# Scores, own key-query and state products over all 128 rows, value product by column halves, biases in the copies

## What was changed

The scores, the own key-query product and the product of queries and state ran over 64 rows per head, on the upper or lower half of the partitions. Now the key-side tile (`z_ak`, `k_own`, `state`) has a copy per head with zeros in the other half, and the matmul runs over all 128 rows. GpSimd writes the zeros; the copies and SiLU write only their half. The key mask of chunk 1 is one full-row matmul per key-value head ahead of the scores, where four one-row matmuls stood behind them, and the third chunk's scores come behind one more gate block. The state product takes 64 columns of M per head, and the two heads of a pair alternate between the upper and lower half of the output partitions; before it took 128 columns for each head and used half. The queries' products with the state come after all four heads. The bias of v is added in the copies of v and of the state, where a third matmul per head added it in the value product. The diff, cut to its core:

```diff
@@ -121,7 +121,9 @@
         Q_AT = ROWS_AT + 5 * ROW_BYTES
         Q_BYTES = ML_HEADS * E * 4
         C_AT = Q_AT + Q_BYTES
-        sb("arena", [P, (C_AT + 4 * Z * 4) // 4])
+        GATES_AT = C_AT + 4 * Z * 4
+        AK_AT = GATES_AT + NK * (LOW_ROWS + GATE_ROWS) * 4
+        sb("arena", [P, (AK_AT + KV_HEADS * W * 4) // 4])
 
         def at(offset, name, shape, dt=F32):
             return nc.alloc_sbuf_tensor_at(name, [P, *shape], dt, offset=base + offset)
@@ -181,14 +183,16 @@
         xo = sb("xo", [P, NK, W])
         att = sb("att", [P, 4, E])
         zv = sb("zv", [P, ML_HEADS, E])
-        z_ak, z_av = sb("z_ak", [P, W]), sb("z_av", [P, W])
-        state, n_sel = sb("state", [P, 2, P]), sb("n_sel", [P, 2, ML_HEADS])
+        z_ak, state = at(AK_AT, "z_ak", [KV_HEADS, W]), at(AK_AT, "state", [ML_HEADS, P])
+        z_av, n_sel = sb("z_av", [P, W]), sb("n_sel", [P, 2, ML_HEADS])
         n_own, g_own = sb("n_own", [1, 2 * P]), sb("g_own", [GATE_ROWS, E])
-        gate_w, wg = sb("gate_w", [P, NK, GATE_ROWS]), sb("wg", [P, NK, LOW_ROWS + GATE_ROWS], F32R)
+        gate_w = sb("gate_w", [P, NK, GATE_ROWS])
+        wg, k_own = at(GATES_AT, "wg", [NK, LOW_ROWS + GATE_ROWS], F32R), at(GATES_AT, "k_own", [ML_HEADS, E])
         vec = sb("vec", [P, VECS])
         rows = sb("rows", [ML_HEADS, ROWS4])
         ident = sb("ident", [P, P])
-        keys_off = sb("keys_off", [1, CHUNK])
+        keys_off = sb("keys_off", [P, CHUNK])
+        b_v = sb("b_v", [P, ML_HEADS, ML_V])
         ones, ones_r = sb("ones", [P, P]), sb("ones_r", [P, 2], F32R)
         head_sel = sb("head_sel", [P, ML_HEADS, ML_HEADS])
         eps, unused = sb("eps", [P, 1]), sb("unused", [1, 1])
@@ -389,6 +393,7 @@
             nc.gpsimd.memset(zeros4[:, :], 0.0).then_inc(s["mem_made"], 1)
             nc.gpsimd.memset(n_sel[:, :, :], 0.0).then_inc(s["mem_made"], 1)
             nc.gpsimd.memset(head_sel[:, :, :], 0.0).then_inc(s["mem_made"], 1)
+            nc.gpsimd.memset(z_ak[:, :, :], 0.0).then_inc(s["zeros_made"], 1)
             pool.wait_ge(s["mem_made"], 9)
             for h in range(ML_HEADS):
                 nc.gpsimd.memset(head_sel[:, h, h:h + 1], 1.0).then_inc(s["mem_made"], 1)
@@ -407,6 +412,10 @@
             pool.wait_ge(s["k_done"], 1)
             nc.gpsimd.memset(row_1[0:ML_HEADS, :], 1.0).then_inc(s["rows_made"], 1)
             nc.gpsimd.memset(row_d[0:ML_HEADS, 0:1], 0.0).then_inc(s["rows_made"], 1)
+            nc.gpsimd.memset(k_own[:, :, :], 0.0).then_inc(s["zeros_made"], 1)
+
+            pool.wait_ge(s["scored"], 3)
+            nc.gpsimd.memset(state[:, :, :], 0.0).then_inc(s["zeros_made"], 1)
 
             pool.wait_ge(s["decay_exp"], 1)
             for tile in (decay, decay_t):
@@ -494,8 +505,14 @@
                 high(*item)
             def z_keep(b):
 
+                if b == AK:
+                    act.wait_ge(s["zeros_made"], 2)
                 act.wait_ge(s["block_done"], max(b + 1, MQ))
-                for z, lo, hi in z_places(b):
+                if b == AK:
+                    for kv in range(KV_HEADS):
+                        r = half_of(kv)
+                        ins = nc.scalar.activation(z_ak[r, kv, :], z_psum(b)[r, 0:W], ACT.Identity, bias=column("b_in", b)[r, :])
+                for z, lo, hi in z_places(b) if b != AK else ():
                     ins = nc.scalar.activation(z, z_psum(b)[:, lo:hi], ACT.Identity, bias=column("b_in", b))
                 ins.then_inc(s["z_made"], 1)
 
@@ -558,7 +575,10 @@
             k_silu(0)
             k_silu(1)
             act.wait_ge(s["qk_conv"], 1)
-            nc.scalar.activation(qk[:, :, :], qk[:, :, :], ACT.Silu).then_inc(s["qk_made"], 1)
+            for h in range(2):
+                r = half_of(h)
+                nc.scalar.activation(k_own[r, h::2, :], qk[r, 0:2, :], ACT.Silu)
+            nc.scalar.activation(qk[:, 2:4, :], qk[:, 2:4, :], ACT.Silu).then_inc(s["qk_made"], 1)
 
             act.wait_ge(s["gate_rows"], 1)
             nc.scalar.activation(row_c[0:4, 0:PR], row_c[0:4, 0:PR], ACT.Exp, bias=small[:, 2:3])
@@ -855,7 +875,8 @@
 
             def v_keep(h):
                 dve.wait_ge(s["v_done"], h + 1)
-                nc.vector.tensor_copy(zv[:, h, :], bank[h][:, 0:E]).then_inc(s["v_kept"], 1)
+                nc.vector.tensor_scalar(zv[:, h, :], bank[h][:, 0:E], column("b_in", MV + h), None, ALU.add)\
+                    .then_inc(s["v_kept"], 1)
 
             for c in range(3):
                 att_top(c)
@@ -925,7 +946,6 @@
                 .then_inc(s["s_made"], 1)
 
             dve.wait_ge(s["den_done"], 1)
-            nc.vector.tensor_copy(den[:, :], head_rows).then_inc(s["den_kept"], 1)
             floor = own_rows[:, 1, :]
             after(nc.vector.scalar_tensor_tensor(out=den_inv[:, :], in0=head_rows, scalar=-1.0, in1=floor, op0=ALU.mult,
                                                  op1=ALU.max))
@@ -942,11 +962,16 @@
             dve.wait_ge(s["og_made"], 1)
 
             dve.wait_ge(s["m_done"], NK)
+            dve.wait_ge(s["zeros_made"], 3)
             after(nc.vector.tensor_tensor(by_bank(ml_t[:, :, :]), pair(6), by_bank(og[:, :, :]), ALU.mult))
+            dve.wait_ge(s["n_kept"], 1)
+            dve.wait_ge(s["v_bias_loaded"], 16)
             for h in range(ML_HEADS):
 
                 dve.wait_ge(s["block_done"], MV + h + 1)
-                nc.vector.tensor_copy(state[half_of(h), h // 2, :], state_psum(h)[half_of(h), :]).then_inc(s["c_kept"], 1)
+                r = half_of(h)
+                nc.vector.scalar_tensor_tensor(out=state[r, h, :], in0=b_v[r, h, :], scalar=n_sel[r, h // 2, h:h + 1],
+                                               in1=state_psum(h)[r, :], op0=ALU.mult, op1=ALU.add).then_inc(s["c_kept"], 1)
             dve.wait_ge(s["num_done"], 1)
             nc.vector.tensor_tensor(by_bank(ml_h[:, :, :]), pair(4), by_bank(ml_t[:, :, :]), ALU.mult)\
                 .then_inc(s["ml_made"], 1)
@@ -1101,18 +1126,25 @@
             z_block(MO)
             pe.wait_ge(s["z_made"], MO)
             pe.wait_ge(s["av_kept"], 1)
-            for c in range(3):
+
+            def score(c):
+
                 k0 = chunk(c)[2]
-                for u in range(2):
-                    for kv in range(KV_HEADS):
-                        r = slice(kv * HD, (kv + 1) * HD)
-                        dst = scores(c, kv)[:, u * P:(u + 1) * P]
-                        ins = mm(dst, queries(c, u)[r, :], z_ak[r, k0:k0 + P], start=True, stop=True)
-                        if c == 1:
-
-                            ins = mm(dst[:, 0:CHUNK], ones[0:1, 0:2 * chunk(c)[1]], keys_off[:, :], start=False, stop=True,
-                                     skip_group_check=True)
+                for kv in range(KV_HEADS):
+                    dst = scores(c, kv)
+                    if c == 1:
+
+                        mm(dst.rearrange("p (u t) -> p u t", u=2)[:, :, 0:CHUNK], ones[:, 0:2 * chunk(c)[1]],
+                           keys_off[:, :].unsqueeze(1).to_broadcast([P, 2, CHUNK]), start=True, stop=True)
+                    for u in range(2):
+                        ins = mm(dst[:, u * P:(u + 1) * P], queries(c, u), z_ak[:, kv, k0:k0 + P], start=c != 1, stop=True,
+                                 skip_group_check=c == 1)
                 ins.then_inc(s["scored"], 1)
+
+            score(0)
+            score(1)
+            z_block(MO + 1)
+            score(2)
 
             def turn(c):
                 n = 2 * chunk(c)[1]
@@ -1140,7 +1172,7 @@
                 project(MV + h, bank[h][:, 0:E], E0).then_inc(s["v_done"], 1)
 
 
-            for b in range(MO + 1, MV):
+            for b in range(MO + 2, MV):
                 z_block(b)
 
             pe.wait_ge(s["gate_exps"], 1)
@@ -1213,8 +1245,7 @@
             pe.wait_ge(s["qk_made"], 1)
             pe.wait_ge(s["spread_kept"], 1)
             for h in range(ML_HEADS):
-                r = half_of(h)
-                k, q = qk[r, h // 2, :], qk[r, 2 + h // 2, :]
+                k, q = k_own[:, h, :], qk[:, 2 + h // 2, :]
                 mm(head_part(4, h), k[:, 0:P], q, start=True, stop=True)
                 c = 2 * E + 2 * (h // 2)
                 ins = mm(bank[4 + h % 2][0:2, c:c + 2], k[:, P:], q[:, P:], start=True, stop=True)
@@ -1246,12 +1277,10 @@
             ins.then_inc(s["den_done"], 1)
             m_row(5)
 
-            pe.wait_ge(s["den_kept"], 1)
             for h in range(ML_HEADS):
-                dst, bias = head_part(4, h), BIAS_ROWS + h * ML_V
+                dst = head_part(4, h)
                 mm(dst, v_tok[:, h, :], decay[:, nth(h), :], start=h // 2 == 0, stop=False, skip_group_check=True)
                 mm(dst[:, P:], v_tail[:, h, :], decay_t[:, nth(h), :], start=False, stop=False, skip_group_check=True)
-                mm(dst, rows[:, bias:bias + ML_V], den[:, :], start=False, stop=False, skip_group_check=True)
             m_row(6)
 
             def spread_rows(src, done):
@@ -1267,19 +1296,21 @@
```

(47 more changed lines are left out.)

## The program it belongs to

```python
h = rmsnorm(x, norm1_g)
z = h @ w_in + b_in
aq, ak, av, mq, mk, mv, mo, mi, mf = jnp.split(z, idx, axis=-1)
mq, mk = silu(causal_dwconv([mq, mk], w_qk_conv, b_qk_conv))      # 4 heads of 64
att = window_sink_attention(aq, ak, av, sinks)    # 8 query heads, 2 key-value heads of 64, window of 2 chunks of 64
# mLSTM matrix memory, chunkwise; q, k of 64, v of 128 per head
s_qk  = einsum('bhntk,bhnsk->bhnts', q, k) * exp(d - m_t)
num = einsum('bhnts,bhnsv->bhntv', s_qk, v) + w_inter * einsum('bhntk,bhnkv->bhntv', q, c_prev)
den = sum(s_qk) + w_inter * einsum('bhntk,bhnk->bhnt', q, n_prev)
ml  = sigmoid(mo) * num / maximum(abs(den), exp(-m_t))
x = x + concat([rmsnorm(att, g_att), rmsnorm_per_head(ml, g_ml)]) @ w_out
u = causal_dwconv(rmsnorm(x, norm2_g) @ w_up, w_conv, b_conv)     # 1024 -> 2 x 2816
x = x + (silu(gate) * up) @ w_down                                # 2816 -> 1024
return rmsnorm(x, final_g)
```

## Baseline

| | |
|---|---|
| median of 3 runs | 275.17 us |
| profiled execution: its own time | 275.9 us |
| its span on the slowest core (core 1) | 274.2 us |
| spans of the 8 cores | 268.3 to 274.2 us |
| PE busy | 261.6 us (95%) |
| DVE, ACT busy | 153.9 us, 134.8 us |
| DMA | 59.94 MB, mean 219 GB/s |
| chain that ended last | PE 81%, DMA 11%, ACT 2%, DVE 1% |

### Its profile

How to read it: one execution, slowest core, us unless ns; L and a number is a source line. 1 busy time by engine, 2 the same in 40 slices (tenths; PEclk the granted TensorE clock), 3 DMA queues, 4 the chain that set the end, 5 groups by cost and what they waited for, 6 DMA issues and landing times.

```text
span 274.2 us, 4792 instructions; the slowest of 8 cores (268.3 to 274.2 us)
## 1 busy us (share of the span) xinstructions
PE 261.6 (95%) x1911; PEld 241.6 (88%) x1911; DVE 153.9 (56%) x335; ACT 134.8 (49%) x276; POOL 5.9 (2%) x30
## 2 busy tenths in 40 slices
PE   6699997999999999999999999999999999999991
PEld 6588897998898998789989999999999999999990
DVE  0346737999939860441123275776665665666652
ACT  3476664988669534402011236454545445445453
POOL 4000010000000010001000000000000000000000
PEclk9599999999599997999999999999999999999999
DMA  5999999969022940000899999999999999920002
GB/s 93 313 324 321 328 335 333 298 188 285 2 79 79 302 156 0 2 0 2 265 277 333 331 338 344 327 281 327 322 345 325 346 325 286 353 100 1 2 0 77
DMA packets 17312, 59.94 MB, mean 219 GB/s; under 512 B 1926, under 2 KB 2566, under 8 KB 17286
## 3 DMA queue, kind: packets, MB, share of 16 engines
q1 hardware_dynamic: 16858, 58.45, 65.6%
q0 software_dynamic: 288, 1.06, 1.4%
q10 hardware_dynamic: 144, 0.13, 0.1%
HBM read 59.11 MB, written 0.52 MB: 218 GB/s over the span
## 4 chain that ended last, share of the span: by engine, by line
PE 81%; DMA 11%; SPq 3%; ACT 2%; DVE 1%; issue 1%; DVEq 0%; ACTq 0%
PE ps L1335 29%; PE ps L1027 13%; PE ps L1344 7%; DMA raw<-in_x_rows 7%; PE ps L1287 5%; DMA raw<-in_x_prior_t 4%; PE ps L1347 4%; PE ps L1019 3%; PE ps L1278 3%; PE ps L1020 3%; PE ps L1021 3%; PE ps L1110 1%; SPq L366 1%; SPq L363 1%; PE ps L1260 1%; PE ps L1089 1%
## 5 line engine op out<-in xcount | busy, mean ns | idle before, releaser
L1335 PEld LDWEIGHTS ps<-h,raw 128*128 128x128 f32 x480 | 56.0, 190 | 1.2
L1335 PE MATMUL ps<-h,raw 128*128 128x130 f32 x480 | 56.2, 275 | 0.0
L1027 PE MATMUL ps<-xo,raw 128*128 128x130 f32 (+2 forms) x288 | 39.5, 299 | 0.0
L1027 PEld LDWEIGHTS ps<-xo,raw 128*128 128x128 f32 x288 | 37.6, 201 | 1.7 <-issue 0.8
L976 DVE TENSOR_TENSOR down_lo<-raw,down_hi 128x1024 fp32r<-128x1024 f32 x15 | 18.4, 1226 | 9.9 <-ACT down_hi L653 9.9
L982 DVE SCALAR_TENSOR_TENSOR u_lift<-ps,vec,u_lift 128x128 f32<-128x128 f32 x44 | 15.4, 350 | 11.9 <-ACT u_lift L659 11.1
L659 ACT ACTIVATE u_lift<-ps,vec 128x128 f32<-128x128 f32 x22 | 10.1, 457 | 23.1 <-PE ps L1335 23.1
L1335 PE MATMUL ps<-h,raw_rows 128*128 128x130 f32 x160 | 18.9, 274 | 0.0
L1335 PEld LDWEIGHTS ps<-h,raw_rows 128*128 128x128 f32 x160 | 18.5, 190 | 0.2
L1019 PE MATMUL ps<-kp_hi,xt_hi 128*128 128x256 f32 x56 | 17.0, 304 | 0.0
L665 ACT ACTIVATE act_hi<-act_f 128x128 fp32r<-128x128 f32 x22 | 6.8, 310 | 20.1 <-DVE act_f L990 20.1
(11 more groups left out here) (245 smaller groups left out, 463.7 us busy)
## 6 DMA issues: line engine op xcount, KB each, us to landing
raw<-in_w_blocks SPq DMA_DIRECT2D x54, 512.0 KB, 14.0
raw<-in_w_down SPq DMA_DIRECT2D x15, 512.0 KB, 15.0
raw_rows<-in_w_blocks SPq DMA_DIRECT2D x10, 512.0 KB, 12.8
raw<-in_x_rows SPq DMA_DIRECT2D x9, 512.0 KB, 18.7
raw<-in_x_prior_t SPq DMA_DIRECT2D x8, 448.0 KB, 12.2
raw_rows<-in_w_down SPq DMA_DIRECT2D x7, 512.0 KB, 13.7
raw_x<-in_w_blocks SPq DMA_DIRECT2D x4, 512.0 KB, 12.2
raw<-in_x_own_t SPq DMA_DIRECT2D x2, 512.0 KB, 12.8
```

Of the source, the lines that this page charges most:

```text
L1027: ins = mm(dst, w_part(b, k), xo[:, k, first:], start=k == 0, stop=k == NK - 1)
L1335: ins = mm(up_bank(i, j)[:, 0:E], w_part(b, k), h2[:, k, :], start=k == 0, stop=k == NK - 1)
```

## Timing with the edit

The kernel now needs 3.4% less time.

The kernel takes 266.33 us (median of 4 runs, 266.06 to 298.02) where the one before, run beside it, takes 275.47 (275.08 to 276.19): the ratio is 0.966, 95% interval 0.963 to 0.969. The slowest core's span fell from 274.2 to 264.5 us, the fastest core's from 268.3 to 262.0.

A forecast was written before the change was run, and what follows sets the result against it. Took TensorE to bound the stretch from 66 us on. Dip-free base 268.3 plus 0.9 to the measured median, less 8.1 saved, gives 261.1; with 1 us for a core that still dips, 262 us, range 258.5 to 267.

The forecast's parts named there:

- TensorE bounds the stretch: From 66 us on, shortening TensorE's own sequence shortens the end, as long as VectorE and the weights keep up.
- State product: State stage of 9.24 us: overlapping column halves bring the product to 4.3 us, with a 1.2 us tail; 3.7 us saved.
- Value product: Value product: loses four bias matmuls of 0.33 us and the row switches beside them; 2 us saved, an estimate.
- Scores: Scores and mask, 5.35 us: full-row matmuls at 0.22 us each, fourteen needing 3.1 us; 1.5 us counted as saved.
- Key-query product: Own key-query product: full rows in place of half rows save about 8 x 0.11 = 0.9 us.
- The clock: Half-clock dips behind thin matmuls mostly go, so the base is core 3's 268.3 us, not core 1's 274.2.
- 1 us is left for a core that still dips: Allowance of 1 us, added to 261.1 us, for a core whose granted clock still falls.
- From profile to measured time: Whole kernel: 0.9 us added to the profiled span of 268.3 us to reach the measured median.
- work 8.1: Total saving forecast on TensorE over scores, key-query product, value product and state stage: 8.1 us.

## Review

### Why the prediction was right in sign and too low by 4 us

**The main cause of the measured gain is work taken from TensorE, 6.1 us on a core at full clock, and half clock that no longer sets in, some 2.7 us more on the slowest core.** Put back one at a time, two parts cost the most. With the bias of v put back alone into the value product (a third matmul per head, over 4 rows) the kernel took 271.0 us, not 266.3: 1.33 us of matmuls, and behind them 7 of 8 cores at half clock. With the state product alone back at 128 columns it took 269.0 us, its 64 passes 7.14 us in place of 3.64. Scores, masks and their order put back alone gave 267.45. On the slowest core of the kernel before, the half clock lay behind the scores (3.1 us against the dip-free core) and behind the key-query product (1.5 us); on other cores it lay behind the value product.

The forecast was 262 us with a range of 258.5 to 267. The measured 266.33 lies inside, 0.7 us from the upper end: the terms that were off nearly all erred to the same side, and it is luck that they stopped short of it.

1. **TensorE bounds the stretch, so its work sets the end.** Right but for one place. On the core that stayed at full clock the stages that changed saved 6.1 us, and its span fell by 6.3. The one place is the softmax (4).

2. **State product: column halves overlap, 3.7 us saved.** Right, and a little small: the stage went from 9.24 to 4.95 us, of which the overlap is 3.5. I had expected 4.3 us for the product from a pair of attention matmuls that took 0.58 us; in a long row of them it is 3.64, a full half. The Trainium skill, "TensorEngine Tiling (Array Packing)", section "Key Properties", says that different tiles can load weights and multiply in parallel; by that rule two halves would at best reach a factor of two, and the trace agrees with 7.14/3.64 = 1.96.

3. **Value product: 2 us saved.** Too much: the work was 1.33 us, the four bias matmuls alone; I had added the row switches beside them, and these stayed (0.42 and 0.31 us a head as before).

4. **Scores: 1.5 us saved, while VectorE keeps up.** This step failed. The scores lost 0.97 us, but VectorE had the split of a token tile (1.28 us) ahead of the first softmax's normalisation, and TensorE then stood still for 0.7 to 1.0 us. Only 0.3 us came through. I had read the absence of long waits as slack without asking how much. On the dip-free core of the kernel before, the normalised tile was ready at 75.19 us (74.51 + 0.68) and TensorE took it at 75.24, 0.05 us later:

```profile
74.51 0.68 DVE L847 TENSOR_TENSOR probs<-probs,inv 4x512 f32<-4x512 f32 x1
...
75.24 0.41 PE L1123 MATMUL ps<-ident,probs 4*128 4x4 f32 x4
```

   On the slowest core it was ready at 76.49 and taken at 79.65, but that slack was made by the dip, and went with it. With the two steps of VectorE exchanged the wait was gone on all cores and the kernel took 264.08 us.

5. **Key-query product: 0.9 us saved by full rows.** This failed too: 0.17. Half rows are not dearer by themselves. Three of the four heads took 0.42 + 0.12 us with 64 rows and with 128, each behind the two-column matmul of the head before it. Only the first head gained: behind full-row work it took 0.42 us over half rows and takes 0.22 over full rows, and that is the whole saving. The Trainium skill, "TensorE: Matmul & The Clock Gate", section "LDWEIGHTS (loading the stationary operand)", says that the time of a weight load goes by columns and not by rows; the trace agrees, as the weight loads of this product took 182 to 187 ns over 64 rows and 186 to 192 over 128. The 0.33 us per score matmul that I had taken for the price of half rows was the alternation with one-row masks: with half rows kept and only masks and order changed, the scores took 3.3 us, as with full rows.

6. **The clock: the dips follow the thin matmuls, so most go; 1 us is left for a core that still dips.** Right in its direction, but the 1 us was too small. The scores' dip (6 cores of 8 before), the key-query's (3) and the value product's (4) were all gone, and each came back when its own part was put back (on 6, 3 and 7 cores, in one profiled execution each). In the scores it is the one-row masks or the order of the chunks that brings it, which were not tried apart. What I had not seen is that the new standstill would bring a dip of its own, on 4 of 8 cores at the first value projection (16 passes in 3.0 to 3.5 us, not 2.05). The slowest core lay 2.5 us above the dip-free one, where I had allowed 1. Not all of such a distance is the clock: between the scores and the output projection the slowest core lost 1.9 us of the 2.5 to the dip-free one after the change, and 4.6 of 5.9 before it, and the rest is mostly that it began the scores later (0.8 and 1.3 us). With VectorE's two steps exchanged no core dips, and the spans still lie 2.9 us apart, 259.5 to 262.4, as the starts of the scores do. I had put all 5.9 us down to the clock.

7. **From profile to measured time: 0.9 us.** Too little: I had taken the median of other runs less the span. The profiled execution itself took 275.9 us at a span of 274.2, so 1.7; after, 266.28 at 264.5, so 1.8.

Together: 262 + 2.0 (work 8.1 - 6.1) + 0.9 (item 7) + 1.5 (item 6) = 266.4, against 266.3 measured. The shares of the single parts in whole-kernel time (bias 4.7, state product 2.7, scores 1.1 us) compare different chips and may be too small: with each kernel set against the kernel before on its own chip they are 5.5, 3.5 and 2.0 us. They need not add up, as a dip in one place can stand in for one in another; the stage times don't depend on that.

### What to carry to other kernels

Price a thin matmul (few rows, few columns) by what happens to the clock behind it as well as by its own record: four 4-row matmuls of 0.33 us each cost 4.7 us or more, as full-size work ran at half clock after them. Before counting a gain on the bounding engine, find the next value it takes from another engine and subtract: when that value is ready is the most it can gain, until the other engine's order is changed too. Compare dip-free cores to get the work, and the slowest cores to get the time; before putting the distance between two cores down to the clock, take off what already lay between them at the start of the stage.

### What the runs showed of the hardware that was not expected

- Half clock sets in while TensorE is 100% busy by the profile. In the value product with its 4-row matmuls it fell amid records of 2, 4 and 128 rows, and the full-size matmuls of 256 columns behind them took 0.21 us in place of 0.12 from 116.4 to 120.7 us.
- Matmuls on zeros brought it just as real numbers did (7 of 8 cores each).
- Half-row matmuls on alternating halves of the partitions follow each other more closely: 8 passes of 128 columns in 0.65 us, against 0.90 over full rows.
- Two 64-column weight tiles in alternating column halves double the rate: 64 passes in 3.64 us, not 7.14, in the changed kernel without a dip on any core.
- A standstill of 1.0 us behind tiny transposes was followed by half clock on 4 of 8 cores; without the standstill and with the same transposes it was 0 of 8. It does not always follow: over all the profiled kernels that keep the standstill, 11 of the 29 cores that stood still for 0.9 to 1.0 us fell, and none of the 11 that stood still for 0.5 to 0.7 us.
